# Query tiles moved among the index products and the sample's groups of a hybrid decoder step

## What was changed

PE's second query tile is no longer one block between the sample's groups: one of its 16 matmuls follows each of the 12 pairs of index products, and the other four come after the last pair. The third query tile takes its place between the groups. On ACT the ten copies of the first query tile, formerly one block between the groups, are taken one at a time after every second relu, from the third on; the second tile's copies take that block's place.

```diff
@@ ACT
+            def rotary_parts(t, e):
+                eng.wait_ge(rope_out, t - 1)
+                for hf in range(2):
+                    src = gemm_out(e + hf)
+                    c = slice(hf * HALF, (hf + 1) * HALF)
+                    nc.scalar.copy(raw[:, t % 2, c], src[:, 0:HALF])
+                    yield
+                    for q in range(4):
+                        last = nc.scalar.copy(swp[32 * q:32 * q + 32, t % 2, c], src[32 * (q ^ 1):32 * (q ^ 1) + 32, 0:HALF])
+                        if q == 3:
+                            last.then_inc(gemm_ev, 1)
+                        yield
+            parts = rotary_parts(5, E_Q)
             for u in range(24):
...
                 nc.scalar.activation(sm[:, u % 2, 0:nk], bank[4 + u % 4][:, 0:nk], ACT.Relu, scale=IDX_SCALE).then_inc(pi_ev, 1)
+                if u >= 2 and u % 2 == 0:
+                    next(parts, None)
             for g in range(GRP):
                 if g == 1:
-                    rotary_tile(5, E_Q)
+                    rotary_tile(6, E_Q + 2)
...
-            for m in range(1, CT):
+            for m in range(2, CT):
                 rotary_tile(5 + m, E_Q + 2 * m)
@@ PE
+            def tile_steps(e, w, rhs):
+                for hf in range(2):
+                    slot_free(e + hf)
+                    for k in range(KT):
+                        ins = pe.matmul(bank[(e + hf) % 4][:, 0:HALF], w[:, k, :], rhs[:, k, half_cols[hf]], start=(k == 0), stop=(k == KT - 1))
+                        if k == KT - 1:
+                            ins.then_inc(gemm_mm, 1)
+                        yield
+            fill = tile_steps(E_Q + 2, weights(Q, 1), hnT)
             for u in range(0, 24, 2):
...
                 for hh in range(2):
                     pe.matmul(bank[4 + (u + hh) % 4][:, 0:nk], ...).then_inc(pi_mm, 1)
+                next(fill)
+            for _ in fill:
+                pass
             for g in range(GRP):
                 if g == 1:
-                    tile_product(E_Q + 2, weights(Q, 1), hnT)
+                    tile_product(E_Q + 4, weights(Q, 2), hnT)
...
-            for m in range(2, CT):
+            for m in range(3, CT):
                 tile_product(E_Q + 2 * m, weights(Q, m), hnT)
```

## The program it belongs to

```python
hn = _rmsnorm(x, g_pre_mix)
xl, gate, q, k, v, qi, ki, wi = _split_proj(hn @ w_in)
q = _rope(q.reshape(B, T, N_HEADS, HEAD_DIM), pos)            # 4 query tiles of 128 columns
k = _rope(k..., pos); qi = _rope(qi..., pos); ki = _rope(ki..., pos)

def _index_scores(qi, wi, ki):                                # prompt, and again per sample
    dots = einsum('...thd,...sd->...ths', qi, ki) * IDX_DIM ** -0.5
    return einsum('...ths,...th->...ts', relu(dots), wi) * IDX_HEADS ** -0.5
# prompt: top 128 keys of each query's block; sample: top 256 of 2048 cached + new keys
# attention over the kept keys, output projection, residual, squared-ReLU MLP
```

## The kernel as it stood

| what | before |
|---|---|
| median of 3 runs | 813.6 us (813.38 to 817.75) |
| the profiled execution's span | 814.0 us |
| PE, DVE, ACT busy | 772.5, 513.2, 450.3 us |
| index pairs of 256, 384, 512 columns, weight loads' starts apart | about 1.1, 1.3, 1.55 us |
| first index product | 62.70 us |
| first sample group, PE | 79.84 us |
| first step of cached keys, PE | 120.60 us |

### Its profile

The page is one execution under the profiler, slowest core; times in us unless marked ns, Lnnn a source line. Parts: engine busy times, 40 slices in busy tenths (PEclk is TensorE's granted clock), DMA queues, the critical chain, the costliest instruction groups (busy, mean ns, idle before and its releaser), DMA issues.

```text
span 814.0 us, 17256 instructions
## 1 busy us (share of the span) xinstructions
PE 772.5 (95%) x6315; PEld 654.1 (80%) x6315; DVE 513.2 (63%) x984; ACT 450.3 (55%) x902; POOL 100.9 (12%) x113
## 2 busy tenths in 40 slices
PE   5997999999999998999999999999999999999994
PEld 4862577745776653469999999999999999999993
DVE  4638999999574436864878785444447755544444
ACT  4546555511386565766568787443347777633440
POOL 0797353300000001000000000000000100000000
PEclk9998999999999999999999999999999999999997
DMA  8454429999829999643135555555555655555451
GB/s 314 153 167 151 145 105 336 390 394 382 289 65 360 308 339 387 226 163 133 46 115 178 170 170 176 182 169 171 177 173 185 213 180 170 172 176 181 162 174 55
DMA packets 69792, 166.90 MB, mean 205 GB/s; under 512 B 8995, under 2 KB 14628, under 8 KB 69348
## 3 DMA queue, kind: packets, MB, share of 16 engines
q1 hardware_dynamic: 64484, 145.54, 52.6%
q10 hardware_dynamic: 2592, 10.59, 3.7%
q0 software_dynamic: 2656, 9.98, 3.3%
HBM read 161.40 MB, written 4.67 MB: 204 GB/s over the span
## 4 chain that ended last, share of the span: by engine, by line
PE 84%; DVE 5%; ACT 4%; DMA 3%; issue 3%; SPq 1%; DVEq 0%; ACTq 0%
PE bank L1950 48%; PE bank L1517 9%; PE bank L1757 5%; PE bank L1931 5%; PE bank L1627 3%; PE bank L1733 3%; PE bank L1662 3%; DMA regX<-in_cv 1%; DMA regQ<-in_ck 1%; PE bank L1855 1%; PE bank L1867 1%; DVE scp L1100 1%; PE bank L1600 1%; PE bank L1641 1%; PE bank L1880 1%
## 5 line engine op out<-in xcount | busy, mean ns | idle before, releaser
L1367 DVE TENSOR_TENSOR w_lo<-w_raw,w_hi 128x1024 fp32r<-128x1024 f32 x128 | 156.8, 1225 | 120.4 <-ACT w_hi L927 119.8
L927 ACT CAST w_hi<-w_raw 128x1024 fp32r<-128x1024 f32 x128 | 134.1, 1048 | 88.6 <-DMA w_raw<-in_w_mlp 88.6
L1950 PE MATMUL bank<-hn_hi,w_hi 128*128 128x272 f32 x512 | 148.0, 289 | 0.9 <-ACT regQ L909 0.9
L1950 PE MATMUL bank<-h_lo,w_hi 128*128 128x272 f32 x512 | 148.5, 290 | 0.0
L1950 PE MATMUL bank<-hn_hi,w_lo 128*128 128x272 f32 x512 | 148.1, 289 | 0.0
L1950 PE MATMUL bank<-h_hi,w_hi 128*128 128x272 f32 x512 | 147.7, 289 | 0.0
L1950 PE MATMUL bank<-h_hi,w_lo 128*128 128x272 f32 x512 | 147.6, 288 | 0.0
L1950 PE MATMUL bank<-hn_lo,w_hi 128*128 128x272 f32 x512 | 147.1, 287 | 0.0
L1950 PEld LDWEIGHTS bank<-hn_hi,w_hi 128*128 128x128 f32 x512 | 96.3, 188 | 1.2 <-ACT regQ L909 1.1
L1950 PEld LDWEIGHTS bank<-hn_lo,w_hi 128*128 128x128 f32 x512 | 96.4, 188 | 0.1
L1950 PEld LDWEIGHTS bank<-h_hi,w_hi 128*128 128x128 f32 x512 | 96.5, 188 | 0.0
(11 more groups left out here) (288 smaller groups left out, 1386.3 us busy)
## 6 DMA issues: line engine op xcount, KB each, us to landing
w_raw<-in_w_mlp SPq DMA_DIRECT2D x128, 512.0 KB, 3.4
arena<-in_ck SPq DMA_DIRECT2D x96, 256.0 KB, 5.3
arena<-in_cv SPq DMA_DIRECT2D x96, 256.0 KB, 4.4
regQ<-in_ck SPq DMA_DIRECT2D x32, 256.0 KB
regX<-in_cv SPq DMA_DIRECT2D x32, 256.0 KB, 4.1
wring<-in_w_in ACTq DMA_DIRECT2D x12, 512.0 KB, 5.9
wring<-in_w_in SPq DMA_DIRECT2D x8, 512.0 KB, 8.4
regX<-in_xT SPq DMA_DIRECT2D x4, 544.0 KB, 5.7
```

Of the source, the lines that this page charges most:

```text
L927: nc.scalar.copy(w_hi[n % 4][:, :], w_raw[n % 4][:, :]).then_inc(w_hi_rd, 1)
L1367: vec.tensor_tensor(w_lo[n % 4][:, :], w_raw[n % 4][:, :], w_hi[n % 4][:, :].bitcast(F32), ALU.subtract).then_inc(w_lo_rd, 1)
L1950: ins = pe.matmul(out, lhs[s][:, k * P:(k + 1) * P], rhs(k), start=(first and k == 0 and i == 0), stop=(last and k == KT - 1 and i == 2))
```

## Measured

Run time went up by 0.63%.

The changed kernel took 820.42 us (median of 5 runs, 819.59 to 821.48) beside 815.33 us for the kernel before in the same session (5 runs, 813.38 to 817.75): ratio 1.0063, 95% interval 1.0039 to 1.0087, about 5.1 us slower. The profiled execution took 819.59 us, its span is 817.8 us.

The account below looks back on a forecast made before the run. The prediction took PE to set the end around the change: 7.6 us saved less 3.5 us of stretch is 4.1 us, of which DVE's slack lets 2.7 survive; 813.6 - 2.7 = 810.9 us, range 808.6 to 813.2.

Parts of the forecast that it names:

- DVE's slack is 6.2 us, and the delay is taken from it: DVE's chain to the low weights: ready 203.75 us, PE wants them 209.93; 3.5 us delay leaves 2.7 us of gain.
- The forecast's other side: Index products to DVE's mask: stretch grows 7.5 us, DVE passes its slack by 1.3 us and ends the stage, 814.9 us.
- The index stretch grows by 3.5 us: Index products: half clock on PE, about 2.3 us, and ACT's copies, about 1.2 us, end the stretch some 3.5 us later.
- There is room on PE between the pairs: Index products: PE waits for ACT, whose relus wait for DVE's sums; a filling matmul costs 0.48 us at full clock.
- At half clock two to three pairs slip, about 2.3 us: Index products, 63 to around 68 us: filling matmuls of about 0.95 us against pairs 1.1 us apart.
- ACT's copies cost 1.2 us: ACT in the index products: ten copies of 0.38 us between relus with little slack, 0.1 us per pair, about 1.2 us.
- the 4 us by which PE was to be earlier: Start of the cached-key steps: PE there 7.6 - 3.5 = 4.1 us sooner.

## Afterwards

### Why the prediction was wrong: a longer stretch, and a collision it did not see

The forecast was 2.7 us faster; the kernel became 5.1 us slower. The main cause: DVE's chain of sums, top-k and mask, which had 6.2 us of slack (its low parts of the weights were ready at 203.75 us, PE wanted them at 209.93), came 10.0 us late. PE had nothing to set against that, waited 4.45 us for the low weights, and lost 1.6 us more to half clock (1.2 of 2.4 GHz) behind that wait (16 matmuls 3.77 us for 2.20). 10.0 less 6.2 plus 1.6 is 5.4 us; in the traces PE is 5.54 us later behind these products. The 10.0 us are the top-k's start, 82.47 us before and 92.51 us after: 6.0 us from a last sum that starts later, 3.1 us from that sum lasting 3.83 us for 0.75, and 1.0 us from the three additions behind it. The traced index products began 0.6 us earlier than before; counted from them the chain is 10.6 us late, 6.6 of it from the later start of the last sum, and 10.6 less 6.2 is the wait of 4.45 us.

- **"DVE's slack is 6.2 us, and the delay is taken from it": right.** With DVE alone made 10 us late in the kernel before, PE waited 3.7 us and the kernel was 0.44% slower (interval 0.28% to 0.61%). The forecast's other side, a stretch of index products grown by 7.5 us and DVE past its slack by 1.3 us, had the right path. Its stretch was near by luck: the reason given, that matmuls at half clock and ACT's copies delay each other, is not what the runs showed.
- **"The index stretch grows by 3.5 us": wrong, 7.4 us.** From the first pair of index products to the sample's first group it was 17.1 us before and 24.5 us after. With idle matmuls ahead of the stretch that keep the clock at full speed the two kernels needed 16.18 and 19.85 us. So filling costs 3.7 us at full clock, and half clock adds another 3.7 us.
- **"There is room on PE between the pairs": the step that failed inside it.** The prediction's sum took 0.48 us for a filling matmul, a sixteenth of the tile's block of 7.60 us, and gave the filling at full clock no cost at all. Between pairs it took 0.66 us, and with the 0.84 us of a pair of 384 columns made 1.50 us where DVE's pace was 1.3 us: PE became the pacer.
- **"At half clock two to three pairs slip, about 2.3 us": mis-sized.** It took the clock to be back at 68 us, as before. Filled, the stretch held the half clock for 10 us in both traces, not 7; a pair with its filling matmul then took 2.36 us instead of 1.1, the filling matmul 1.20 us of it where the sum had 0.95.
- **"ACT's copies cost 1.2 us": near the truth alone, wrong as a term of the sum.** With ACT's copies among the relus and PE's stream left alone, DVE's top-k came 20.63 us behind the first index product for 19.77, 0.9 us later. But with PE's filling and no copies the filled pairs took the same 2.36 and 1.50 us as with both: where PE paces the pairs, the copies hide behind it.
- **The collision was missing from the sum.** Copying the first query tile early lets POOL turn it, by three products, at 86.4 us (88.2 before), as soon as its queue is free; the longer stretch put DVE's last two-input operations there. With POOL held back until DVE had read its sums, and nothing else altered, the changed kernel took 814.22 us beside 815.85 for the kernel before, 6.2 us under its 820.42. Put into the kernel before in POOL's way, thirteen two-input operations of no use took 12.48 us where 9.5 us were due; fourteen max operations took their 0.73 us each.

The Trainium skill, SBUF — State Buffer, section "SBUF: two separate sides", says that a DVE operation with two SBUF inputs and a GpSimd operation that reads SBUF contend for one shared port pair, an exclusive lock for the whole instruction. The traces agree on the exclusion: the sum beside POOL's products took 3.83 us for 0.75. The page has the one that starts first win; here the sum's row starts at 85.85 us, ahead of POOL's first product at 86.44 us, and still it lasted until 89.68 us, past two products. Why the sum did not finish first is not shown.

PE gained nothing either: it saved the block of 7.60 us between the groups and paid 7.4 us in the stretch, so the steps of cached keys began at 120.08 us, 57.96 us behind the first pair where it had been 57.90 us.

Three variants without the collision beat the kernel before by about a quarter of a per cent: POOL held back (0.9975 of its time), filling only from the fifth pair (0.9972), the clock kept up (0.9977). None reached the 4 us by which PE was to be earlier. With the clock kept up PE reached the low weights 4.75 us earlier and had to wait 1.0 us for DVE there; with the late filling it came only 1.4 us earlier, without that wait. How long the half clock lasts when PE is filled from the first pair on (10 to 17 us in five traces) stays unexplained.

### What to carry to other kernels

Before filling gaps on one engine, follow the chain that these gaps feed: here each microsecond added between the pairs also moved 120 us of gapless DVE work with 6 us of slack. Price a filling matmul at its cost between other shapes and at the clock that stretch really has, not as a share of a solid block. Two delays that run side by side on two engines do not add up. When an input becomes ready earlier, ask which engine will start on it earlier, and whether its operations get along with what then runs beside them.

### What the runs showed of the hardware that was not expected

- A two-input DVE operation on SBUF tiles next to POOL's products: one sum of 0.75 us lasted 3.83 us in one trace of the changed kernel, and three sums that take 2.33 us took 5.40 us in both; fourteen max operations of 512 columns took 0.695 us each, the ones beside such products like the others.
- PE's rows without a gap do not mean that the clock comes back: in the changed kernel PE was busy in 4.00 of the 4.00 us from 70 to 74 us, at 0.50.
- Keeping the clock up at one place can move the loss: the kernel before, with five idle matmuls at 59 to 62 us, had full clock at the index products and half clock at 78 to 82 us, and was 0.28% slower (0.07% to 0.49%).
